# Down-projection of one FFN tile moved into the up-projection loop of the next

### Which function is being tuned?

```python
def conv_ffn(h, g, shift, scale, w_up, cw, cb, w_down, rows):
    hn = modulate(rmsnorm(h, g), shift, scale)
    v, gt = jnp.split(hn @ w_up, 2, axis=-1)
    return (v * jax.nn.silu(dwconv(gt, cw, cb, rows))) @ w_down
...
        h = h + g1 * (mix @ w_out[i])
        h = h + g2 * conv_ffn(h, norm2_g[i], sh2, sc2, ffn_w_up[i], ffn_conv_w[i], ffn_conv_b[i], ffn_w_down[i], rows)
...
    return rmsnorm(h, final_g)
```

### What was edited?

The loop over the hidden blocks of tile `ti` now also carries the eight down-projection groups of tile `ti - 1`, one after each even block from 2 to 16; each of them takes a PSUM bank from the same rotation. After the last of them (block 16) the final RMSNorm of tile `ti - 1` is issued inside the loop. The transposes of the next tile stay at the end of the loop, and what follows them on TensorE is now the next tile's first block. The product of the gate and the value has two buffers, the residual tiles rotate through three (the third is the former output buffer, and the final norm writes in place). The last tile's down-projection and norm come behind the loop.

```diff
--- before.py
+++ after.py
@@ -1004,11 +1004,17 @@
         return sl3
 
     xns = [xn, A.alloc([4, 1024], BF16)]
-    p3b2_load(0)
-    if NT > 1:
-        p3b2_load(1)
+    hs3 = hs_ + [ot[0]]
+    actb2 = [actb, A.alloc([NF, 512], BF16)]
+
+    def ld_h(ti):
+        t0_ = ti * 512
+        P.dma("pool", hs3[ti % 3], h1_d[t0_:t0_ + 512, :].rearrange("(s p) d -> p s d", p=128), reads=["h1_d"], writes=[("hs", ti % 3)], semkey=("hs", ti % 3))
+
+    for ti in range(min(3, NT)):
+        ld_h(ti)
     pend = [wu_load(0), wu_load(1)]
-    norm_part(hs_[0], ("hs", 0), 4, xns[0], ("xn2", 0), junk, ssb, "ssb")
+    norm_part(hs3[0], ("hs", 0), 4, xns[0], ("xn2", 0), junk, ssb, "ssb")
     tr_part(4, a2, sh2, hn2, "hn2", xns[0], ("xn2", 0))
 
     cvb = [A.alloc([512], F32) for _ in range(3)]
@@ -1022,14 +1028,39 @@
         stt("dve", cvv[:, :, 0:63], gv[:, :, 1:64], fwv[:, f_, 2:3], cvv[:, :, 0:63], ALU.mult, ALU.add, [("ps", bg), "sm", ("cvb", gs)], [("cvb", gs)])
         act(sgf[gs], cv, AF.Silu, [("cvb", gs), "sm"], [("sgf", gs)], bias=fcb[:, f_:f_ + 1])
 
+    cur_t = [0]
+
     def ffn_tail2(f_, bv, bg, gs):
-        tt("dve", actb[:, f_, :], B(bv), sgf[gs], ALU.mult, [("ps", bv), ("sgf", gs)], [("actb", f_)])
+        tt("dve", actb2[cur_t[0] % 2][:, f_, :], B(bv), sgf[gs], ALU.mult, [("ps", bv), ("sgf", gs)], [("actb", cur_t[0] % 2, f_)])
+
+    def down_group(tj, s_, hf):
+        sj = tj % 3
+        b = nb()
+        for f_ in range(NF):
+            mm(B(b), actb2[tj % 2][:, f_, s_ * 128:(s_ + 1) * 128], wd_bf[:, f_, hf * 512:(hf + 1) * 512], f_ == 0, f_ == NF - 1,
+               [("actb", tj % 2, f_), "wd_bf"], [("ps", b)])
+        tt("dve", hs3[sj][:, s_, hf * 512:(hf + 1) * 512], B(b), hs3[sj][:, s_, hf * 512:(hf + 1) * 512], ALU.add, [("ps", b), ("hs", sj)], [("hs", sj)])
+
+    def fin_tile(tj):
+        sj = tj % 3
+        t0_ = tj * 512
+        ss, rs = ssf[:, 0:4], ssf[:, 4:8]
+        for s_ in range(4):
+            act(junk, hs3[sj][:, s_, :], AF.Square, [("hs", sj)], ["junk", "ssf"], accum_out=ss[:, s_:s_ + 1])
+        ts("dve", rs, ss, 1.0 / D, EPS, ALU.mult, ALU.add, ["ssf"], ["ssf"])
+        act(rs, rs, AF.Sqrt, ["ssf"], ["ssf"])
+        P.op("dve", lambda e: e.reciprocal(out=rs, in_=rs), reads=["ssf"], writes=["ssf"])
+        for s_ in range(4):
+            stt("dve", hs3[sj][:, s_, :], hs3[sj][:, s_, :], rs[:, s_:s_ + 1], fg_bc, ALU.mult, ALU.mult, [("hs", sj), "ssf", "fg_bc"], [("hs", sj)])
+        P.dma("pool", y_d[t0_:t0_ + 512, :].rearrange("(s p) d -> p s d", p=128), hs3[sj], reads=[("hs", sj)], writes=["y_d"], semkey=("yst", sj))
+        if tj + 3 < NT:
+            ld_h(tj + 3)
 
     for ti in range(NT):
-        sl = ti % 2
-        t0 = ti * 512
+        cur_t[0] = ti
         prev = None
         prev2 = None
+        dq = [(s_, hf) for s_ in range(4) for hf in range(2)] if ti > 0 else []
         for f_ in range(NF):
             w3 = pend.pop(0)
             nxt = ti * NF + f_ + 2
@@ -1047,31 +1078,23 @@
                 ffn_tail2(*prev2)
             prev2 = prev
             prev = (f_, bv, bg, gs)
+            if dq and f_ >= 2 and f_ % 2 == 0:
+                down_group(ti - 1, *dq.pop(0))
+                if not dq:
+                    fin_tile(ti - 1)
             if f_ == 11 and ti + 1 < NT:
                 nsl = (ti + 1) % 2
-                norm_part(hs_[nsl], ("hs", nsl), 4, xns[nsl], ("xn2", nsl), junk, ssb, "ssb")
+                norm_part(hs3[(ti + 1) % 3], ("hs", (ti + 1) % 3), 4, xns[nsl], ("xn2", nsl), junk, ssb, "ssb")
+        assert not dq
         ffn_tail1(*prev)
         ffn_tail2(*prev2)
         ffn_tail2(*prev)
         if ti + 1 < NT:
             tr_part(4, a2, sh2, hn2, "hn2", xns[nsl], ("xn2", nsl))
-        for s_ in range(4):
-            for hf in range(2):
-                b = nb()
-                for f_ in range(NF):
-                    mm(B(b), actb[:, f_, s_ * 128:(s_ + 1) * 128], wd_bf[:, f_, hf * 512:(hf + 1) * 512], f_ == 0, f_ == NF - 1, [("actb", f_), "wd_bf"], [("ps", b)])
-                tt("dve", hs_[sl][:, s_, hf * 512:(hf + 1) * 512], B(b), hs_[sl][:, s_, hf * 512:(hf + 1) * 512], ALU.add, [("ps", b), ("hs", sl)], [("hs", sl)])
-        ss, rs = ssf[:, 0:4], ssf[:, 4:8]
-        for s_ in range(4):
-            act(junk, hs_[sl][:, s_, :], AF.Square, [("hs", sl)], ["junk", "ssf"], accum_out=ss[:, s_:s_ + 1])
-        ts("dve", rs, ss, 1.0 / D, EPS, ALU.mult, ALU.add, ["ssf"], ["ssf"])
-        act(rs, rs, AF.Sqrt, ["ssf"], ["ssf"])
-        P.op("dve", lambda e: e.reciprocal(out=rs, in_=rs), reads=["ssf"], writes=["ssf"])
-        for s_ in range(4):
-            stt("dve", ot[0][:, s_, :], hs_[sl][:, s_, :], rs[:, s_:s_ + 1], fg_bc, ALU.mult, ALU.mult, [("hs", sl), "ssf", "fg_bc"], ["ot"])
-        P.dma("pool", y_d[t0:t0 + 512, :].rearrange("(s p) d -> p s d", p=128), ot[0], reads=["ot"], writes=["y_d"], semkey="yst")
-        if ti + 2 < NT:
-            p3b2_load(ti + 2)
+    for s_ in range(4):
+        for hf in range(2):
+            down_group(NT - 1, s_, hf)
+    fin_tile(NT - 1)
     P.barrier()
     return finish()
```

### What does the profiler show before the change?

The page is one execution under the profiler, slowest core; times in us unless marked ns, Lnnn a source line. Parts: engine busy times, 40 slices in busy tenths (PEclk is TensorE's granted clock), DMA queues, the critical chain, the costliest instruction groups (busy, mean ns, idle before and its releaser), DMA issues.

```text
span 5025.2 us, 57206 instructions; the slowest of 8 cores (4980.3 to 5025.2 us)
## 1 busy us (share of the span) xinstructions
PE 3731.2 (74%) x20144; PEld 1744.2 (35%) x20144; DVE 2140.7 (43%) x3108; ACT 1700.5 (34%) x2615; POOL 317.2 (6%) x330
## 2 busy tenths in 40 slices
PE   6542265302039949999999589989998999989997
PEld 4331132101014424444444234444444444444443
DVE  5543132485821213333333244444444444444444
ACT  3332264122222224444444143333333333333332
POOL 2221000020210000000000000000000000000000
PEclk9776587656569979999999789999999999999999
DMA  5445833101043141222222333333333333333332
GB/s 188 143 151 163 140 130 117 56 0 52 0 153 111 59 113 48 80 79 77 76 76 80 110 113 126 126 126 122 117 118 118 122 120 119 118 118 105 112 113 100
DMA packets 129560, 526.72 MB, mean 105 GB/s; under 512 B 10752, under 2 KB 19968, under 8 KB 123648
## 3 DMA queue, kind: packets, MB, share of 16 engines
q1 hardware_dynamic: 89104, 352.93, 21.9%
q0 software_dynamic: 40176, 170.14, 10.5%
HBM read 416.86 MB, written 132.91 MB: 109 GB/s over the span
## 4 chain that ended last, share of the span: by engine, by line
PE 49%; DVE 17%; ACT 12%; issue 9%; DMA 8%; POOL 2%; another core or an unknown queue 2%; DVEq 1%; ACTq 0%; POOLq 0%; SPq 0%
PE ps L263 47%; DVE arena L276 9%; ACT arena L279 9%; DVE arena L267 6%; ACT arena L283 2%; DMA hw_d<-arena 2%; POOL arena L285 2%; DVE arena L271 1%; DMA wd_d<-arena 1%; DVE arena L273 1%; PE ps L580 1%; DMA u_d<-arena 1%; DMA arena<-h_d 1%; DMA wo_d<-arena 1%
## 5 line engine op out<-in xcount | busy, mean ns | idle before, releaser
L263 PE MATMUL ps<-arena 128*128 128x512 bf16 (+5 forms) x18336 | 3587.2, 378 | 828.7 <-DMA arena<-lw_d 261.0
L263 PEld LDWEIGHTS ps<-arena 128*128 128x128 bf16 (+3 forms) x18336 | 1600.4, 104 | 2790.6 <-issue 1139.0
L279 ACT ACTIVATE arena<-arena 128x512 f32<-128x512 f32 (+7 forms) x982 | 708.2, 727 | 1597.4 <-DVE arena L276 761.3
L267 DVE TENSOR_TENSOR arena<-ps,arena 128x512 bf16<-128x512 f32 (+1 forms) x720 | 494.2, 686 | 969.0 <-PE ps L263 915.8
L267 DVE TENSOR_TENSOR arena<-arena 128x32 f32<-128x32 f32 (+5 forms) x1016 | 664.5, 684 | 349.4 <-ACT arena L283 168.6
L276 DVE SCALAR_TENSOR_TENSOR arena<-ps,arena 128x504 f32<-128x504 f32 x704 | 522.6, 742 | 390.3 <-ACT arena L279 352.6
L279 ACT ACTIVATE arena<-ps,arena 128x512 f32<-128x512 f32 (+3 forms) x740 | 506.6, 701 | 456.7 <-PE ps L580 194.1
L580 PE MATMUL ps<-arena 128*128 128x128 bf16 x1552 | 105.0, 229 | 277.6 <-DVE arena L271 272.9
L279 ACT ACT_TABLE_LOAD x133 | 170.6, 1283 | 399.0 <-DVE arena L276 246.6
L283 ACT CAST arena<-arena 64x256 bf16<-64x256 f32 (+1 forms) x128 | 110.9, 867 | 540.4 <-DVE arena L267 237.1
L273 DVE TENSOR_SCALAR arena<-arena 128x4 f32<-128x4 f32 (+1 forms) x66 | 11.2, 170 | 546.7 <-ACT arena L279 546.6
(11 more groups left out here) (35 smaller groups left out, 415.3 us busy)
## 6 DMA issues: line engine op xcount, KB each, us to landing
arena<-wu_d SPq DMA_DIRECT2D x352, 512.0 KB, 3.8
arena<-x SPq DMA_DIRECT2D x32, 2048.0 KB, 9.0
h_d<-arena POOLq DMA_DIRECT2D x16, 2048.0 KB, 8.0
arena<-h_d POOLq DMA_DIRECT2D x16, 2048.0 KB, 17.8
y<-arena POOLq DMA_DIRECT2D x16, 2048.0 KB, 10.7
arena<-wmod SPq DMA_DIRECT2D x12, 2048.0 KB, 12.7
arena<-wdn SPq DMA_DIRECT2D x22, 512.0 KB, 4.6
wu_d<-wup POOLq DMA_DIRECT2D x4, 2816.0 KB, 92.8
```

The source lines that it names most:

```text
L263: P.op("pe", lambda e: e.matmul(out, lhsT=lhsT, rhs=rhs, start=start, stop=stop, **kw), reads=reads, writes=writes, signal=signal)
L267: P.op(eng, lambda e: e.tensor_tensor(out=out, in0=in0, in1=in1, op=op), reads=reads, writes=writes)
L279: P.op("act", lambda e: e.activation(out=out, in_=in_, func=func, **kw), reads=reads, writes=writes)
```

### How long did it take before?

| | |
|---|---|
| time, median of 2 runs | 5214.31 us (5039.56 and 5389.07) |
| profiled execution: its own time | 5026.83 us |
| profiled execution: span of the slowest core | 5025.2 us (cores 4980.3 to 5025.2) |
| busy share, whole span | PE 74%, DVE 43%, ACT 34%, PEld 35%, POOL 6% |
| one tile of the last stage, 4617 to 4748 us | 131 us: PE busy 120.85, DVE 62.09, ACT 46.24; PE clock 0.96 |

### What was predicted before the run?

TensorE was taken to set the pace, with about 10 us idle per 131 us tile. Longer waits added about 16.5 us a tile, 248 us over 15 tiles on 5027; predicted 5270 us, range 5160 to 5350.

### Faster or slower?

Slower: a run takes 4.3% more time than it did.

| | before | with the change |
|---|---|---|
| all runs, median | 5082.45 us (10 runs, 5020.7 to 5389.07) | 5295.62 us (11 runs, 5206.32 to 5738.83) |
| profiled execution, span of the slowest core | 5025.2 us | 5250.4 us |
| the same, median of cores 0 to 3 and of 4 to 7 | 5018.6 and 5006.5 us | 5213.2 and 5198.7 us |
| one tile of the last stage, core 2 | 130.80 us: PE busy 120.65, clock 0.96 | 143.54 us: PE busy 119.50, clock 0.93 |

The ratio is 1.0434 with a 95% interval of 1.0363 to 1.0504: slower by about 4.3%. Both kernels had runs in which one die ran at a lower clock, so this ratio, and those of the experiments, are taken from undisturbed runs alone and not from the medians.

A forecast was written before the change was run, and what follows sets the result against it.

The forecast's parts named there:

- the largest term: Final norm behind block 16: only about two blocks fit before the first unreleased bank; some 13 us idle, 8.7 more.
- the second term: Transposes at the loop's end: next block reads the tile still being evicted, so 8.4 us lie bare, 6.8 more.
- The wait at the next tile's norm: Norm at block 11: still about two blocks and one down group to hide behind; 4.00 us become perhaps 5.
- The clock: Matmuls behind a longer idle: the clock may also fall; no size given, left to the range.
- The way to the other side: Interleaved groups hide both norms: 8.5 us a tile vanish against 6.8 for transposes, ending near 5000 us; no separate chance.

### Why was the prediction right?

The kernel became slower by 4.3% because the change took the work away behind which two delays on VectorE and ScalarE had run. On core 2 one tile, read from the profile before and after, lost 12.7 us (143.54 against 130.80 us). The tiles of the kernel before were not all alike: from transposes to transposes they took 130.0 to 134.7 us on core 2, 132.2 in the mean, against 144.0 with the change. That is 11.8 us a tile, and 15 tiles make 177 us; core 2 grew by 174.5 us in the profiles (5025.2 to 5199.7), the median of cores 4 to 7 by 192 (5006.5 to 5198.7).

The final norm, named as the largest term: the prediction said that with the norm behind block 16 TensorE meets a bank that is not yet released after about two blocks, set 6.9 us of blocks against about 19 us of norm and tails, and forecast about 13 us idle, 8.7 more than before (13 less the 4.5 of before is 8.5). It was 12.24 us against 4.49, 7.75 more. The mechanism held, but that the size came so near was luck, because both sides of the subtraction were too large and the errors cancelled. TensorE had one block left and not two: it ran from the start of the last add at 4538.44 to 4541.78, 3.3 us. And from the end of that add to the end of the product that frees the bank it took 14.74 us (4539.13 to 4553.87) and not 19.2. Before, the product that the prediction read (it is the first of the following loop, block 0's, and not the second) stood behind a second convolution, and that one waited for ScalarE. From the kernel before:

```profile
4635.28 1.58 DVE L276 SCALAR_TENSOR_TENSOR arena<-ps,arena 128x504 f32<-128x504 f32 x2
4639.63 1.59 DVE L276 SCALAR_TENSOR_TENSOR arena<-ps,arena 128x504 f32<-128x504 f32 x2 [2.77 <-ACT arena L279]
4641.14 0.68 DVE L267 TENSOR_TENSOR arena<-ps,arena 128x512 bf16<-128x512 f32 x1
```

With the change block 15's product comes right behind one convolution and waits for nothing. The wait of 2.77 us and the second convolution are the 4.4 us between the two chains.

With the norm alone put back behind the transposes the wait at block 18 disappeared, 1.78 us remained elsewhere, and the kernel ran at 1.0021 (0.9937 to 1.0106) of the time before. So the place of the norm in the queues was the main cause: undoing it alone took 10.1 us off the changed kernel's 143.54 us a tile. Nothing of the norm's own work was at fault; it is the same work in either place.

The page "TensorE: Matmul & The Clock Gate" of the Trainium skill, section "Architectural detail", calls ScalarE and VectorE strict first-in-first-out queues. The trace agrees: block 16's convolution, whose copy on ScalarE had ended at 4546.52, started on VectorE only at 4551.69, right after the norm's four row scalings, 12.6 us after the last add. The page "Perfetto Trace Analysis" of the Trainium skill, under "Optimization Strategy", says that a gap that repeats can mean too little PSUM for the next tile. Here the same gap of 12.24 us repeats in every tile shown, but with the same eight banks 1.78 us of waiting was left once the norm moved, so the gap was one of order.

The transposes, the second term: the prediction said that their evictions, which had run behind the down-projection, would now lie bare before block 0, 8.4 us idle and 6.8 more than before. It was 7.02 us (6.67 in the next tile), about 5.4 more. With two groups put back behind the transposes the wait fell to nothing, the tile lost 7.0 us, and the ratio fell to 1.0127 (1.0098 to 1.0156). The mechanism was right and the size too large: the prediction took the chain from the first transpose to the last eviction as it was before, 10.37 us (4710.82 to 4721.19), but there the tails of the last blocks ended later relative to the transposes. In the changed kernel the same chain took 8.83 us (4569.53 to 4578.36). Before the evictions VectorE finishes the loop's last product, in the kernel before

```profile
4714.61 0.69 DVE L267 TENSOR_TENSOR arena<-ps,arena 128x512 bf16<-128x512 f32 x1 [0.32 <-ACT arena L279]
```

which ends at 4715.30, 4.48 us behind the first transpose; with the change it ends at 4572.46, 2.93 us behind it. The difference, 1.55 us, is that of the two chains.

The wait at the next tile's norm, issued at block 11: forecast at about 5 us in place of 4.00, measured at 4.78 (2.31 and 2.47).

The clock: the prediction left it open whether longer idle time would also slow the matmuls. It did not add a loss on core 2: PE was busy 119.50 us a tile against 120.65 before, although the mean granted clock fell from 0.96 to 0.93. Matmuls did run at or near the lower clock level for 3 us behind the waits of 12.24 and 7.02 us (0.50 and 0.52), but before the change they did so too, behind the wait of 4.00 us (0.50), and the lower mean lies partly in the waits themselves (0.59 within the 12.24 us).

The sum was thus too large, 16.5 us a tile against the 12.7 of the tile shown and 11.8 in the mean. The total came nearer than its terms: forecast 243 us above the 5027 us of before, and 4.3% of 5027 is 218 us. This nearness is luck, for the time is that of the slowest core, and in the profile this one ended 51 us behind core 2, with stretches of 100 us at a mean granted clock of 0.79 to 0.81. The prediction did not have this in its sum. Between the fastest run of either kernel the difference was 186 us (5206.32 against 5020.7).

The way to the other side, that the interleaved groups would hide both norms, failed on the groups' place: the last of them ends before the final norm starts, so none is left to run beside it. With the final norm and two groups behind the transposes, and six groups still in the loop, the idle time was 7.35 us a tile and the two fastest runs took 4925.5 and 4926.85 us, against 5021.39 for the fastest run of the kernel before.

### What carries over to other kernels?

Before work is moved away from a place, ask what it hides there: independent matmuls behind a transpose or beside a long normalisation are cover, and that cover is gone when they are interleaved elsewhere. For a shared rotation of PSUM banks, count how many microseconds of matmuls can still be issued before the first bank that the delayed queue has to release, and compare this with the length of the delay; here 3.3 us of matmuls were left when the last add started, and the bank came free 15.4 us after that start. When software pipelining, keep one or two independent groups in reserve for each such delay.

### What did the runs show of the hardware?

A wait can cost more than its own length. The granted clock and the matmuls in short stretches of core 2, for the changed kernel (columns: stretch, its us, then for PE, PEld, DVE, ACT and POOL the busy us with the number of instructions, then PEclk, DMA share, GB/s):

```profile
4541.70:4554.02 12.32, 0.08 (x1) 0.03 (x1) 7.48 (x9) 5.03 (x8) 0.75 (x1) 0.59 0.17 55
4554.02:4557.00 2.98, 2.98 (x8) 1.03 (x9) 0.85 (x2) 1.91 (x3) 0.00 (x0) 0.50 1.02 407
4557.00:4560.00 3.00, 3.00 (x14) 1.33 (x13) 2.00 (x4) 1.30 (x2) 0.13 (x1) 0.92 0.62 246
4560.00:4563.00 3.00, 3.00 (x15) 1.37 (x14) 2.06 (x3) 1.29 (x2) 0.61 (x1) 1.00 0.80 238
```

For the kernel with the norm put back, behind its wait of 7.01 us:

```profile
4458.65:4461.65 3.00, 3.00 (x8) 1.08 (x9) 0.00 (x0) 2.82 (x5) 0.00 (x0) 0.50 0.00 0
4461.65:4464.65 3.00, 3.00 (x15) 1.31 (x14) 0.17 (x1) 2.56 (x5) 0.00 (x0) 0.93 0.00 0
```

And for the kernel before, behind its wait of 4.00 us:

```profile
4682.34:4685.34 3.00, 3.00 (x8) 1.05 (x9) 0.87 (x2) 1.91 (x3) 0.00 (x0) 0.50 0.02 5
```

For the first 3 us behind each of these waits the granted clock was 0.50, the lower of the two levels, 1.2 GHz, and 8 matmuls were counted where 15 ran at 1.00, the 2.4 GHz level. That is why 70 matmuls took 17.12 us in the kernel with the norm put back. In the kernel with both put back no wait of the tile shown was over 2.66 us, and this whole tile ran at 1.00:

```profile
4357.74:4481.63 123.89, 116.54 (x563) 53.09 (x561) 61.55 (x90) 46.24 (x70) 1.49 (x2) 1.00 0.39 128
```

Its 528 matmuls and 32 transposes kept PE busy for 116.54 us, against 119.50 with the change and 120.65 before: 3 to 4 us a tile that no wait row shows, beside the idle time itself. Not every tile of that kernel gained as much. In the next one, with waits no longer, the clock was at 0.50 again behind a wait of 2.06 us:

```profile
4562.28 2.30 PE L263 MATMUL ps<-arena 128*128 128x512 bf16 x8 [2.31 <-DVE arena L267]
4566.64 39.15 PE L263 MATMUL ps<-arena 128*128 128x512 bf16 x172 [2.06 <-DVE arena L267]
```

```profile
4566.64:4569.64 3.00, 3.00 (x8) 1.08 (x9) 2.08 (x3) 1.22 (x3) 0.00 (x0) 0.50 0.23 93
```

PE was busy for 118.83 us in that tile (4481.63 to 4607.41). In the changed kernel the waits at the same two places, 2.31 and 2.47 us, were followed by matmuls at 1.00. So the runs do not show which length of wait lowers the clock.

The busy time is also why putting both back gained 19.65 us a tile, more than the 10.1 and 7.0 of each alone. Of idle time the norm alone took 11.3 us away, the two groups alone 8.0 and both together 16.7, but PE's busy time rose by 1.2 and 1.0 us in the single runs and fell by 3.0 with both.
